# Memory units handed from engine to engine by quarters, and the query block of VectorE ahead of unit 8's low part

## The edit

ScalarE and VectorE signal each quarter of a memory unit, and the next engine waits for the quarter that it reads. VectorE does the inversion for the queries and the query block ahead of the low part of unit 8 (and ahead of the two inversions for the memory rows). TensorE turns the queries ahead of all four first steps of unit 8. ScalarE's high part of unit 10 moves from ahead of the exponentials to behind those of the windowed attention.

```diff
--- before.py
+++ after.py
@@ -186,6 +186,7 @@
         w_in = [sem(f"w_in{i}") for i in range(NSTG)]
         w_his, w_los, w_used = (sem(n) for n in ("w_his", "w_los", "w_used"))
         w_first, w_first_hi, w_first_lo = [sem(f"w_first{j}") for j in range(KU - 1)], sem("w_first_hi"), sem("w_first_lo")
+        w_mem_hi, w_mem_lo = sem("w_mem_hi"), sem("w_mem_lo")
         acc_free, tp_full = sem("acc_free"), sem("tp_full")
         n_g, n_hi, n_lo, m_hi, m_lo = sem("n_g"), sem("n_hi"), sem("n_lo"), sem("m_hi"), sem("m_lo")
         n_ssq, n_rms, n_rstd = sem("n_ssq"), sem("n_rms"), sem("n_rstd")
@@ -220,6 +221,11 @@
             PANELS += [("conv", i) for i in range(CONV_IN // NW)] if l == 0 else []
 
         ACT_READ = [k for k in PANELS if k[0] not in ("o0", "o1")]
+
+        def mem_part(n, j):
+
+            l = int(n >= U_MEM[1])
+            return (KU - 1) * (2 * l + n - U_MEM[l]) + j + 1
 
         def acc_bank(key):
             return acc[PANELS.index(key) % 2]
@@ -426,7 +432,8 @@
                         acc_take((f"m{l}", b))
                     if (j, b) == (0, 0):
                         pe.wait_ge(m_lo, 2 * i + 2)
-                        split(U_MEM[l] + i)
+                    if b == 0:
+                        pe.wait_ge(*((w_mem_lo, mem_part(U_MEM[l] + i, j)) if j + 1 < KU else (w_los, U_MEM[l] + i + 1)))
                     mm = half_unit(outs[b][:, :], U_MEM[l] + i, lambda k: mT_hi[:, k, b * 128:(b + 1) * 128],
                                    lambda k: mT_lo[:, k, b * 128:(b + 1) * 128], range(4 * i, 4 * i + 4), i == 0, i == 1, j, j + 1)
                     if (j, b) == (KU - 1, 1):
@@ -526,8 +533,6 @@
 
 
             steps = memory(1)
-            steps[0]()
-            steps[2]()
 
             pe.wait_ge(q_done, 1)
             bank = tp_take("qT", (qT_out, 1))
@@ -535,8 +540,8 @@
                 mm = pe.transpose(bank[:, c * T:(c + 1) * T], z[0:T, c * 128:(c + 1) * 128], ident[0:T, 0:T])
             mm.then_inc(tp_full, 1)
             turn_qx(0)
-            steps[1]()
-            steps[3]()
+            for n in range(4):
+                steps[n]()
             pe.wait_ge(kT_out, 1)
             pe.wait_ge(qT_out, 1)
             pe.wait_ge(ld["kc"], 16)
@@ -702,6 +707,8 @@
                         for j in range(KU):
                             w = slice(j * NW, (j + 1) * NW)
                             ins = copy(w_hi[:, n % NHI, w], w_stage[:, n % NSTG, w], scale=gains[j])
+                            if j + 1 < KU:
+                                ins.then_inc(w_mem_hi, 1)
                     ins.then_inc(w_his, 1)
 
             def norm_hi(key, dst, src):
@@ -829,7 +836,6 @@
             tp_wait(act, "qT")
             copy(qT[:, :, :], tp_bank("qT")[:, 0:CC * T].rearrange("p (c t) -> p c t", c=CC)).then_inc(qT_out, 1)
             qx_out(0)
-            split_hi(10)
             root_heads("mk0", 128, 8)
 
             def cross_exps(l, p):
@@ -838,6 +844,7 @@
             exps(SO[0:6], p_s, KEYS + 1, 0, 0)
             mk_out(0)
             exps(SO[6:12], p_s, KEYS + 1, 0, 6)
+            split_hi(10)
             cross_exps(0, 0)
             probs_out(0)
             cross_exps(0, 1)
@@ -975,15 +982,18 @@
             def split_lo(*units):
                 for n in units:
 
-                    dve.wait_ge(w_his, n + 1)
                     gains = mem_unit(n)
                     if gains is None:
+                        dve.wait_ge(w_his, n + 1)
                         ins = dve.tensor_tensor(w_lo[:, n % NSTG, :], w_stage[:, n % NSTG, :], w_hi[:, n % NHI, :].bitcast(f32), ALU.subtract)
                     else:
                         for j in range(KU):
                             w = slice(j * NW, (j + 1) * NW)
+                            dve.wait_ge(*((w_mem_hi, mem_part(n, j)) if j + 1 < KU else (w_his, n + 1)))
                             ins = dve.scalar_tensor_tensor(w_lo[:, n % NSTG, w], w_stage[:, n % NSTG, w], gains[j],
                                                            w_hi[:, n % NHI, w].bitcast(f32), ALU.mult, ALU.subtract)
+                            if j + 1 < KU:
+                                ins.then_inc(w_mem_lo, 1)
                     ins.then_inc(w_los, 1)
 
             def times_gain(key, dst, norm, h, rows):
@@ -1079,10 +1089,7 @@
             dve.tensor_reduce(hst[0:T, 0, HC["q"]:HC["q"] + 8], qsq[:, 0:8, :], AX.X, ALU.add)
             dve.wait_ge(h_sq, HN["q"] + 2)
             dve.tensor_reduce(hst[0:T, 0, HC["q"] + 8:HC["q"] + 16], qsq[:, 8:16, :], AX.X, ALU.add).then_inc(h_sum, 1)
-            split_lo(8)
             invert_heads("q", T, 16)
-            for b in range(2):
-                invert(128, R_MEM + b)
             dve.wait_ge(h_r, HN["q"] + 1)
             dve.wait_ge(acc_free, acc_read("q1"))
             heads = z[0:T, 0:1024].rearrange("p (h d) -> p h d", d=HD)
@@ -1097,6 +1104,9 @@
             link(dve.tensor_tensor(qx, qx, hgain(HG_QX[0], T).unsqueeze(1).broadcast_to([T, NXH, HD]), ALU.mult))
             link(dve.tensor_tensor(q, q, tab[0:T, 0, 0, :].unsqueeze(1).broadcast_to([T, NQH, HD]), ALU.mult))
             dve.tensor_tensor(q, q, turned, ALU.add).then_inc(q_done, 1)
+            for b in range(2):
+                invert(128, R_MEM + b)
+            split_lo(8)
             sum_heads("mk0", s[:, 0:512], 128, 8)
             invert_heads("mk0", 128, 8)
 
```

## The program it belongs to

```python
# layer 0; layer 1 has a short gated convolution in place of the windowed attention
h = rms_norm(x, norm_mix[0]);  z = h @ w_in_att            # q | k | v | qx
q, k = rope(rms_norm(q, q_norm)), rope(rms_norm(k, k_norm))
o_self = sliding_window_attention_with_sinks(q, k, v)
for l in (0, 1):                                           # the memory tokens, both layers
    kv = rms_norm(mem, norm_mem[l]) @ w_mem_kv[l]
    mk[l], mv[l] = rms_norm(kv[:, :256], k_g[l]), kv[:, 256:]
o_x = cross_attend(rms_norm(qx, q_norm_x), mk[0], mv[0])
x = x + concat(o_self, o_x) @ w_out
x = x + square(relu(rms_norm(x, norm_mlp) @ w_up)) @ w_down
```

## Where the time went without the edit

| | us |
|---|---|
| median of 3 runs | 352.57 |
| lowest, highest run | 352.12, 364.32 |
| the profiled execution's own time | 353.82 |
| its span, slowest core (core 2) | 352.1 |
| TensorE busy | 321.3 (91%) |
| VectorE busy | 276.3 (78%) |
| ScalarE busy | 253.4 (72%) |
| DMA | 101.39 MB, mean 288 GB/s |

### Profiler output for the unedited kernel

One profiled execution on the slowest core, in us unless ns is written; L12 is line 12 of the kernel. 1 busy time (PEld: TensorE's weight loads), 2 busy tenths in 40 slices (PEclk: granted clock), 3 DMA queues, 4 the chain that ended last, 5 costly groups with the idle time before them and its releaser, 6 DMA issues.

```text
span 352.1 us, 4053 instructions; the slowest of 8 cores (347.8 to 352.1 us)
## 1 busy us (share of the span) xinstructions
PE 321.3 (91%) x1526; PEld 197.0 (56%) x1526; DVE 276.3 (78%) x287; ACT 253.4 (72%) x289; POOL 29.1 (8%) x34
## 2 busy tenths in 40 slices
PE   1699696999998999999999989987989999999994
PEld 1476384447764666656665545464546666656662
DVE  2458869389578997987788889998888877987782
ACT  3397974777566987797778778877588877797760
POOL 0050001353100920000000000000000000000000
PEclk9999999699999999999999999999999999999998
DMA  6999999830359999999999999999999999999801
GB/s 161 305 352 335 314 345 338 308 130 0 121 202 289 342 309 312 324 341 340 335 353 343 331 353 330 346 329 324 312 323 311 327 339 344 334 346 343 294 3 32
DMA packets 15930, 101.39 MB, mean 288 GB/s; under 512 B 1798, under 2 KB 2822, under 8 KB 4136
## 3 DMA queue, kind: packets, MB, share of 16 engines
q1 hardware_dynamic: 15672, 100.60, 86.0%
q0 software_dynamic: 240, 0.54, 0.4%
HBM read 100.32 MB, written 0.82 MB: 287 GB/s over the span
## 4 chain that ended last, share of the span: by engine, by line
PE 63%; DVE 22%; DMA 7%; ACT 3%; SPq 2%; issue 1%; ACTq 0%; DVEq 0%
PE acc L338 11%; PE acc L340 11%; PE acc L339 11%; DVE w_lo L981 10%; PE dn L338 8%; PE dn L339 8%; PE dn L340 8%; DMA w_stage<-wst 7%; DVE w_lo L985 3%; ACT w_hi L690 2%; PE tp L598 1%; PE tp L501 1%; DVE x L1173 1%; PE tp L464 1%; SPq L276 1%
## 5 line engine op out<-in xcount | busy, mean ns | idle before, releaser
L981 DVE TENSOR_TENSOR w_lo<-w_stage,w_hi 128x2048 fp32r<-128x2048 f32 x87 | 197.0, 2302 | 27.8 <-ACT w_hi L690 27.8
L690 ACT ACTIVATE w_hi<-w_stage 128x2048 fp32r<-128x2048 f32 (+1 forms) x91 | 165.8, 1851 | 16.1 <-PE acc L340 8.1
L338 PE MATMUL acc<-w_hi,xT_hi 128*70 128x512 f32 (+1 forms) x192 | 78.1, 407 | 6.3 <-DVE w_lo L981 3.4
L340 PE MATMUL acc<-w_lo,xT_hi 128*70 128x512 f32 (+1 forms) x192 | 76.6, 399 | 0.0
L339 PE MATMUL acc<-w_hi,xT_lo 128*70 128x512 f32 (+1 forms) x192 | 76.5, 398 | 0.0
L338 PE MATMUL dn<-w_hi,uT_hi 128*70 128x512 f32 (+1 forms) x128 | 50.6, 395 | 0.0
L339 PE MATMUL dn<-w_hi,uT_lo 128*70 128x512 f32 (+1 forms) x128 | 50.4, 394 | 0.0
L340 PE MATMUL dn<-w_lo,uT_hi 128*70 128x512 f32 (+1 forms) x128 | 50.3, 393 | 0.0
L338 PEld LDWEIGHTS acc<-w_hi,xT_hi 128*70 128x70 f32 (+1 forms) x192 | 27.0, 141 | 25.5 <-issue 5.9
L340 PEld LDWEIGHTS acc<-w_lo,xT_hi 128*70 128x70 f32 (+1 forms) x192 | 27.1, 141 | 18.3 <-issue 0.8
L339 PEld LDWEIGHTS acc<-w_hi,xT_lo 128*70 128x70 f32 (+1 forms) x192 | 27.2, 141 | 15.0 <-issue 0.4
(11 more groups left out here) (150 smaller groups left out, 332.5 us busy)
## 6 DMA issues: line engine op xcount, KB each, us to landing
w_stage<-wst SPq DMA_DIRECT2D x91, 1024.0 KB, 13.7
w_stage<-wst SPq DMA_DIRECT2D x4, 256.0 KB, 7.6
memx<-mem SPq DMA_DIRECT2D x1, 1024.0 KB, 16.6
xhalo<-xh SPq DMA_DIRECT2D x1, 512.0 KB, 9.6
mkT<-xkT SPq DMA_DIRECT2D x2, 256.0 KB, 21.2
xvs<-xv SPq DMA_DIRECT2D x1, 512.0 KB, 16.8
con_b<-cb SPq DMA_DIRECT2D x1, 342.0 KB, 13.4
x<-xm SPq DMA_DIRECT2D x1, 280.0 KB
```

Of the source, the lines that this page charges most:

```text
L338: pe.matmul(out, a_hi, w_hi[:, sh, w], start=(first and j == 0), stop=False)
L340: mm = pe.matmul(out, a_hi, w_lo[:, sl, w], start=False, stop=(last and j == KU - 1))
L690: return act.activation(out, in_, ACT.Copy, **kw)
L981: ins = dve.tensor_tensor(w_lo[:, n % NSTG, :], w_stage[:, n % NSTG, :], w_hi[:, n % NHI, :].bitcast(f32), ALU.subtract)
```

## Timing with the edit

New time over old: 0.989, so faster.

The changed kernel's time over that of the kernel before is 0.989, 95% interval 0.987 to 0.991: with 352.6 us before, 348.7 us, or 3.9 us less (3.2 to 4.6).

A forecast was written before the change was run, and what follows sets the result against it. Around 50 to 66 us the prediction took a serial chain on VectorE, not the weight stream, to bound the kernel. It summed 352.6 - 6.3 + 1.6 = 347.9 us, range 345.6 to 351.0.

The forecast's parts named there:

- the second one: Cost of 1.6 us from ScalarE's split of unit 10 standing between the exponentials and the copy of the first probabilities.
- the first term: Gain of 6.3 us up to the first score: 6.0 from the earlier chain, perhaps 0.3 from TensorE's restored clock.
- The query block starts 5.0 us earlier: On VectorE, the query block starts at about 49.6 us, 5.0 earlier, and ends at about 55.4.
- First score 6.0 us earlier, and perhaps 0.3 more: First score at about 59.7 us, 6.0 earlier, with perhaps 0.3 more from the restored clock in the first score pairs.
- TensorE keeps its clock: TensorE turns the queries at once and avoids the lower clock of 0.50 seen from 60.4 to 67 us.
- A cost of 1.6 us from the moved split: ScalarE's 1.91 us split of unit 10 delays the first probabilities' copy; slack of 0.3 leaves a cost of 1.6.
- A shift of the chain shifts the end: With the staging ring full, the weight stream restarts only as TensorE frees units, so the end moves with the chain.
- The way to be slower: Moved split opens gaps in TensorE's attention work, lowering its clock for two stretches of 3.3 us each, ending at 354.6.

## Afterwards

### Why the prediction was right

The prediction was 347.9 us out of a sum of 352.6 - 6.3 + 1.6. Measured is 348.7. The signs of both terms and the second one's size were right, and so was the cause, the earlier query block; the first term was too large by about 1 us on most cores, and it took the wrong path from the queries to the first score.

**The main cause.** The kernel got 3.9 us (3.2 to 4.6) faster because VectorE's query block no longer waits for unit 8's split and TensorE no longer idles 2.3 to 3.0 us for it. Counted from the start of ScalarE's square root for the queries, a mark that every core has, the queries are turned at 5.3 us instead of 11.2, and the first turn of probabilities comes 5.25 us earlier on six of eight cores (21.1 instead of 26.35). Of that, 1.4 us are given back in the next 4 us. The output projection begins 3.85 us earlier (40.5 instead of 44.35), and the rest of the kernel takes 256 to 257 us in both. By its parts, on the cores that kept the full clock: the path gives 3.7 us (projection at 42.8 in the kernel before with TensorE kept busy, at 39.1 in the change with ScalarE's split of unit 10 in its old place), the clock 1.5 (44.35 to 42.8), and the moved split takes 1.4 (39.1 to 40.5).

**"The query block starts 5.0 us earlier."** Right: 0.6 us behind the root instead of 5.7, so 5.1. It also ended 0.9 us sooner than I had it (5.3 us behind the root; 55.4 on the profiled core is 6.2). The block itself took 4.6 us instead of 5.4, since GpSimd's squaring no longer falls into it.

**"First score 6.0 us earlier, and perhaps 0.3 more."** This is the step that was mis-sized. The new time came out right, 10.5 us behind the root, which is what 59.7 on the profiled core says, but by luck. From the queries to the first score I had 4.3 us, added up on VectorE (low part, key sums, inversion). It took 5.2 to 5.4, and the path was TensorE's: 0.6 to 0.8 us of waiting until ScalarE has read the accumulator, then four steps of unit 8, and on all eight cores VectorE was idle for 0.4 to 0.6 us ahead of the first score, waiting for TensorE. The block's earlier end made up for it. The old time was read from the slowest core, and that core was the one with the longest stretch at the lower clock (16.5 us; six others 15.5 to 15.8). Up to the first turn of probabilities the gain is 6.7 us there and 5.25 on those six. The span of the slowest core fell by 5.5 us in the profiles, the time by only 3.9. Of 22 further executions of the kernel before, the slowest core was one with a mean clock of 0.990 or less, as on the two cores with the long stretch, in 11; in the others it was not. The 0.3 us for the clock can't be told apart from the 6.0, as the score's old time held part of that loss already; alone the clock is worth 1.5 us on six cores and 2.9 on two.

**"TensorE keeps its clock."** Held on all eight cores in the profile after. With TensorE kept busy in the kernel before, and nothing else changed, it took 351.1 us, so 1.5 of the 3.9 us can be had through the clock alone. But the clock is not safe in the new order: with ScalarE's high part of unit 10 put back, and TensorE's order and its two short waits (0.4 to 1.0 us each) as in the change, four of eight cores fell to the lower level. That cost each 1.5 to 1.7 us at the output projection, and the slowest of them set the time. One core in another execution of the change, the slowest there with 346.7 us, has the mean clock (0.995) of those four.

**"A cost of 1.6 us from the moved split."** Right in kind and nearly in size. The second turn of probabilities follows the first by 3.9 us instead of 2.5, with a wait of 1.28 us; with the split put back it is 2.5 again. Put back alone, the kernel took 348.1 us, less than the change by no more than the noise, and four of its cores had lost their clock. With TensorE kept busy in both kernels, the one without the move was 1.4 us faster (348.8 against 350.2, beside 353.5 for the kernel before, with intervals that overlap a little). Its output projection began 39.1 to 40.0 us behind the root against 40.5 to 41.5, and some of the later cores had a lower clock ahead of this stage; on three cores at full clock it was 39.1 against 40.5.

**"A shift of the chain shifts the end."** Right, one to one, as the 256 to 257 us behind the output projection show in every kernel that was run (to 257.8).

**The way to be slower.** Two stretches at the lower clock, 3.3 us each, were to give 354.6 (the sum is 354.5). The moved split did open a gap (1.28 us ahead of the second turn of probabilities), and the clock held behind it on all eight cores of the profile. A stretch of 3.4 us at the lower level cost 1.5 us, one of 6.8 us 2.9, in the kernel before against itself kept busy.

**What I had not seen.** The sum treats the quarters as a detail, but neither half of the change does it alone. With the quarters alone, in the old order and with ScalarE's split of unit 10 in its old place, the kernel took 350.0 us (2.6 less). With the new order, the moved split and whole units it took 351.6 (1.0 less, 0.4 to 1.6), because TensorE then waits 1.4 to 2.2 us for unit 8's low part and on two cores lost its clock. The two numbers are not alike, as the second has the move's cost of 1.4 us in it; the new order with whole units and without the move was not run. The quarters remove both waits ahead of unit 8: VectorE's for ScalarE and TensorE's for VectorE.

What stays open is why the clock falls on one core and not on another with the same instructions and nearly the same waits, and why it fell so much oftener with the split put back (20 of 40 cores in five executions at a mean of 0.995 or less) than in the change (1 of 24 in three, measured at another time).

### What to carry to other kernels

Where one engine waits for another on a long unit of work, pass it on in the parts in which it is made, and put the block that starts the next serial chain ahead of work which only fills time; here the parts alone gave 2.6 us, the order alone 1.0 with another move's cost of 1.4 in it, and all together 3.9. When an instruction is moved out of a place where it waited for nobody, look at what its engine does in the new place: 1.9 us of ScalarE work between the exponentials and the first copy cost 1.4 us of a gain of 5.3. Read a gain from all cores, by a mark on the same core, before it is read from the slowest: its baseline can hold a lost clock that the others don't have. Check by the waits, too, which engine the next instruction waited for: a forecast that adds up another engine's work can hit the time by luck.

### What the runs showed of the hardware

**The clock of TensorE.** Behind an idle time of 2.3 to 3.0 us the granted clock fell on every core of the kernel before, for 3.4 us on six and 6.8 on two. Two windows of its core 0, behind 2.96 us of idleness:

```profile
60.40:63.80 3.40, 3.40 (x10) 1.58 (x9) 0.35 (x2) 3.38 (x5) 0.98 (x3) 0.51 1.01 357
63.80:67.00 3.20, 3.20 (x15) 1.39 (x15) 2.02 (x9) 2.44 (x9) 1.76 (x3) 0.99 1.01 333
```

The 0.74 of its window 60.4 to 67 is thus a mean of the two levels, 1.2 and 2.4 GHz. The Trainium skill says (TensorE: Matmul & The Clock Gate, Part 1: The HAM clock gate (the "warmup" mystery)) that the gate, which goes by how busy TensorE was, grants either half or all of the pulses and nothing between, and that a separate limit on the peak current, which goes by the die, is a third state at 13/16. The traces agree with the first: in the stage of this change every core stands at 0.50 or 1.00. With TensorE kept busy in the change, the granted clock was 0.81 from about 32 or 34 to 47 or 49 us on cores 4 to 7, the whole of one die. The trace agrees in the value and in the die; that it was this limit, no run here shows. Behind two waits of 0.4 to 1.0 us the clock fell on four cores of eight in one profile, and on none of eight in another whose TensorE program is the same.

**VectorE and GpSimd.** A multiplication of VectorE with both inputs in SBUF took three times as long when GpSimd's squaring of the memory keys began just before it. The kernel before, core 2, and the same instruction after, core 6:

```profile
57.09 1.04 POOL L1332 TENSOR_TENSOR s<-zm 128x512 f32<-128x512 f32 x1 [34.29 <-ACT zm L690]
57.14 1.26 DVE L1097 TENSOR_TENSOR z<-z,con_b 70x256 f32<-70x256 f32 x1
```

```profile
51.55 0.41 DVE L1104 TENSOR_TENSOR z<-z,con_b 70x256 f32<-70x256 f32 x1
```

The four quarters of unit 8's low part took 3.51 us where the squaring began 0.05 us ahead of the last quarter, and 2.72 where it began 0.02 us behind the start of that quarter and was the one that got longer. The change with whole units, core 0 and then core 3:

```profile
52.75 3.51 DVE L992 SCALAR_TENSOR_TENSOR w_lo<-w_stage,con_a,w_hi 128x512 fp32r<-128x512 f32 x4
...
54.67 1.04 POOL L1341 TENSOR_TENSOR s<-zm 128x512 f32<-128x512 f32 x1 [32.53 <-ACT zm L694]
```

```profile
53.51 2.72 DVE L992 SCALAR_TENSOR_TENSOR w_lo<-w_stage,con_a,w_hi 128x512 fp32r<-128x512 f32 x4
...
55.50 1.62 POOL L1341 TENSOR_TENSOR s<-zm 128x512 f32<-128x512 f32 x1 [33.76 <-ACT zm L694]
```

The Trainium skill has this as an exclusive lock on a pair of ports (SBUF — State Buffer, Who interferes with whom): a VectorE instruction with two SBUF inputs and a GpSimd instruction that reads SBUF hold each other up for a whole instruction, and whoever begins first has it. The trace agrees: 0.41 against 1.26 us, and 1.04 against 1.62 the other way round. The earlier query block slips out of it, which is worth 0.8 us of the block. The hold itself has only moved: in the change it falls on the last quarter of unit 8's low part on six of eight cores (1.53 us instead of 0.74), where TensorE is not yet waiting for that quarter.
